# Turning a one-hot gather round in a mixture-of-experts layer: 0/1 matrix stationary, rows moving in two fp32r parts

## The diff under test

The gather is turned round: `M`, now fp32r, is the stationary operand, and the normalised rows move in two fp32r parts, `xhigh` and `xlow`, 512 columns at a time. Sixteen products per pair give the gathered rows, untransposed. ScalarE and VectorE copy one half each to `xg`, and TensorE transposes them in eight steps, placed between the second and third quarter of the down product. The order of work on VectorE in the loop is changed: the hidden rows come after five of the eight additions, and the 0/1 matrix back and the weighing come after the copy of the hidden rows. For the last token tile `x1` is made in two halves, each transposed and copied to `h2T` by itself, both copies on VectorE. The low part of the last tile is now made by VectorE in the middle of the router stage and no longer by GpSimd. `yH` and `yL` move to the place of `h2T`.

```diff
     Pb = at("Pb", [P, 4, KEYS], F32, 144 * KB)
     oTs = at("oTs", [P, SEQ], F32, 156 * KB)
-    xparts = at("xparts", [P, 3, NT, D], BF16, 144 * KB)
+    xhigh = at("xhigh", [P, NT, D], F32R, 144 * KB)
+    xlow = [at(f"xlow{ti}", [P, D], F32R, (160 + 4 * ti if ti < 2 else 176 + 4 * ti) * KB) for ti in range(NT)]
     xin = at("xin", [P, NT + NC, D], F32, 168 * KB)
...
-    xn2 = at("xn2", [P, 2, D], F32, 184 * KB)
 
     acc = at("acc", [P, NT, D], F32, 96 * KB)
     xT = at("xT", [P, KD, P], F32, 112 * KB)
...
-    M = at("M", [P, NT, 2, CAP], BF16, 126 * KB)
+    M = at("M", [P, NT, 2, CAP], F32R, 126 * KB)
     last_rows = at("last_rows", [P, D], F32, 112 * KB)
-    yH = at("yH", [P, D], F32R, 184 * KB)
-    yL = at("yL", [P, D], F32R, 188 * KB)
...
+    yL = at("yL", [P, D], F32R, 132 * KB)
     r_at = [136 * KB]
 
     def rt(name, shape, dt=F32):
...
     onesb = keep("onesb", [P, P], BF16)
+    g1p_at = placed[0]
     g1p = keep("g1p", [P, D], F32)
     g2p = keep("g2p", [P, D], F32)
+    xg = nc.alloc_sbuf_tensor_at("xg", [P, D], F32, offset=g1p_at)
...
             def h2_transposes(ti):
+                if ti == NT - 1:
+                    pe.wait_ge(h2T_a, ti)
+                    pe.wait_ge(h2T_d, ti)
+                    for k in range(KD):
+                        if k % 4 == 0:
+                            pe.wait_ge(x1_ready if k else x1_half, NT if k else 1)
+                        last = tr(PS[:, k // 4, (k % 4) * P:(k % 4 + 1) * P], x1[:, ti, k * P:(k + 1) * P], ident)
+                        if k % 4 == 3:
+                            last.then_inc(h2t_half, 1)
+                    return
                 pe.wait_ge(x1_ready, ti + 1)
                 if ti:
...
                     pe.wait_ge(wr_ready, 1)
-                pe.wait_ge(h2T_a, ti + 1)
-                pe.wait_ge(h2T_d, ti + 1)
+                if ti < NT - 1:
+                    pe.wait_ge(h2T_a, ti + 1)
+                    pe.wait_ge(h2T_d, ti + 1)
                 w = NG + NE
                 for k in range(KD):
+                    if ti == NT - 1 and k % 4 == 0:
+                        pe.wait_ge(h2T_hi if k else h2T_lo, 1)
                     last = mm(PS[:, 2, ti * w:(ti + 1) * w], h2T[:, k, ti * P:(ti + 1) * P], wr[:, k, :],
                               start=(k == 0), stop=(k == KD - 1))
                 last.then_inc(lg_done, 1)
...
 
-            def gather(n, ks=range(KD)):
-
-                if 0 in ks:
+            def gather(n, half, tiles=range(NT)):
+
+                if half == 0:
                     pe.wait_ge(M_ready, n + 1)
-                for k in ks:
-                    for part in range(3):
-                        for ti in range(NT):
-                            last = mm(PS[:, k // 4, (k % 4) * P:(k % 4 + 1) * P],
-                                      xparts[:, part, ti, k * P:(k + 1) * P],
-                                      M[:, ti, :, :].rearrange("p e c -> p (e c)"),
-                                      start=(part == 0 and ti == 0), stop=(part == 2 and ti == NT - 1))
+                for ti in tiles:
+                    lhs = M[:, ti, :, :].rearrange("p e c -> p (e c)")
+                    cols = slice(half * CHUNK, (half + 1) * CHUNK)
+                    mm(PS[:, half, :], lhs, xhigh[:, ti, cols], start=(ti == 0), stop=False)
+                    last = mm(PS[:, half, :], lhs, xlow[ti][:, cols], start=False, stop=(ti == NT - 1))
+                    if ti == NT - 1:
+                        last.then_inc(gx_done, 1)
+
+            def rows_transposes(n):
+
+                pe.wait_ge(xg_lower, n + 1)
+                pe.wait_ge(xg_upper, n + 1)
+                for k in range(KD):
+                    last = tr(PS[:, k // 4, (k % 4) * P:(k % 4 + 1) * P], xg[:, k * P:(k + 1) * P], ident)
                     if k % 4 == 3:
-                        last.then_inc(gx_done, 1)
+                        last.then_inc(xgt_done, 1)
 
             def scatter(s, bank, done, start=True):
...
                     pe.wait_ge(acc_added, it * 8 + 4)
-                    gather(it + 1, range(0, 4))
+                    gather(it + 1, 0)
                     pe.wait_ge(acc_added, it * 8 + 5)
-                    gather(it + 1, range(4, 6))
+                    gather(it + 1, 1, range(0, 2))
                 pe.wait_ge(hid_ready, it + 2)
                 pe.wait_ge(acc_added, it * 8 + 8)
                 for f in range(KF):
                     last = tr(PS[:, 5, f * P:(f + 1) * P], hid[:, f * P:(f + 1) * P], ident)
                 last.then_inc(hidT_done, 1)
                 if more:
-                    gather(it + 1, range(6, KD))
+                    gather(it + 1, 1, range(2, NT))
                 pe.wait_ge(hidT_ready, it + 1)
                 for f in range(KF):
+                    if more and f == 2:
+                        rows_transposes(it + 1)
                     pe.wait_ge(slot_full[8 + f], 16 * it + 16)
                     for n in range(2):
                         for e in range(2):
...
 
+                rows_transposes(it0)
                 with pe.Fori(0, PAIRS - 1) as p:
                     expert_pair(it0 + p)
                 expert_pair(it0 + PAIRS - 1, more=False)
...
                    accum_out=ss[:, S_FFN + ti:S_FFN + ti + 1]).then_inc(ffn_sq, 1)
-                if ti == NT - 1:
-                    h2T_out(ti)
                 act.wait_ge(ffn_rstd, ti + 1)
-                if ti >= 2:
-                    act.wait_ge(rest_ready, ti - 1)
-                fn(xn2[:, ti % 2, :], x1[:, ti, :], ACT.Copy, scale=rstd[:, S_FFN + ti:S_FFN + ti + 1]).then_inc(xn2_ready, 1)
-                act.wait_ge(xn2_ready, ti + 1)
-                fn(xparts[:, 0, ti, :], xn2[:, ti % 2, :], ACT.Copy).then_inc(high_cut, 1)
+                fn(xhigh[:, ti, :], x1[:, ti, :], ACT.Copy, scale=rstd[:, S_FFN + ti:S_FFN + ti + 1]).then_inc(high_cut, 1)
                 if ti + 1 < NT:
                     mix_a(ti + 1)
                     h2T_out(ti)
-                act.wait_ge(rest_ready, ti + 1)
-                fn(xparts[:, 1, ti, :], rest_tmp[:, :], ACT.Copy).then_inc(mid_cut, 1)
 
             act.wait_ge(gdiff, 1)
             fn(gexp[:, :, :], g1t[:, :, :], ACT.Exp).then_inc(gexp_ready, 1)
             act.wait_ge(d21_ready, 1)
             fn(e21[:, :], mt_[:, :], ACT.Exp).then_inc(e21_ready, 1)
 
+            def rows_out(n):
+
+                act.wait_ge(gx_done, n * 2 + 1)
+                fn(xg[:, 0:CHUNK], PS[:, 0, :], ACT.Copy).then_inc(xg_lower, 1)
+
             def xT_upper(n):
 
-                act.wait_ge(gx_done, n * 2 + 2)
+                act.wait_ge(xgt_done, n * 2 + 2)
                 for k in range(4, KD):
                     last = fn(xT[:, k, :], PS[:, 1, (k - 4) * P:(k - 3) * P], ACT.Identity,
                               bias=modcol[:, 2, 0, k:k + 1], scale=modcol[:, 3, 0, k:k + 1])
...
                 if more:
+                    rows_out(it + 1)
                     xT_upper(it + 1)
                 act.wait_ge(scat_done, it * 8 + 8)
                 for n, done in enumerate((y_half, slot_used[11])):
...
+                rows_out(it0)
                 xT_upper(it0)
                 with act.Fori(0, PAIRS - 1) as p:
                     expert_pair(it0 + p)
                 expert_pair(it0 + PAIRS - 1, more=False)
...
             def low_part(ti):
-                dve.wait_ge(mid_cut, ti + 1)
-                tt(xparts[:, 2, ti, :], rest_tmp[:, :], xparts[:, 1, ti, :], ALU.subtract).then_inc(parts_ready, 1)
+
+                dve.wait_ge(ffn_rstd, ti + 1)
+                dve.wait_ge(high_cut, ti + 1)
+                V_.scalar_tensor_tensor(out=xlow[ti][:, :], in0=x1[:, ti, :],
+                                        scalar=rstd[:, S_FFN + ti:S_FFN + ti + 1], in1=xhigh[:, ti, :].bitcast(F32),
+                                        op0=ALU.mult, op1=ALU.subtract).then_inc(parts_ready, 1)
...
@@ -1396,22 +1427,21 @@
                     dve.wait_ge(x1_ready, ti)
                 dve.wait_ge(sum_ready, ti + 1)
                 tt(mixg[:, :], mix_tmp[:, :], g1p[:, :], ALU.mult).then_inc(mixg_ready, 1)
-                if ti:
-                    low_part(ti - 1)
                 dve.wait_ge(mix_rstd, ti + 1)
                 dve.wait_ge(mixg_ready, ti + 1)
-                V_.scalar_tensor_tensor(out=x1[:, ti, :], in0=mixg[:, :],
-                                        scalar=rstd[:, S_MIX + ti:S_MIX + ti + 1], in1=x1[:, ti, :],
-                                        op0=ALU.mult, op1=ALU.add).then_inc(x1_ready, 1)
-                if ti == NT - 1:
+                halves = (slice(0, D),) if ti < NT - 1 else (slice(0, D // 2), slice(D // 2, D))
+                for c_ in halves:
+                    V_.scalar_tensor_tensor(out=x1[:, ti, c_], in0=mixg[:, c_],
+                                            scalar=rstd[:, S_MIX + ti:S_MIX + ti + 1], in1=x1[:, ti, c_],
+                                            op0=ALU.mult, op1=ALU.add
```

(87 more changed lines are left out.)

## The program it belongs to

```python
def hierarchical_moe(h, w_group, b_group, w_router, b_router, w_gate, w_up, w_down):
    g_logits = (h @ w_group + b_group).astype(jnp.float32)
    g_prob = jax.nn.softmax(g_logits, axis=-1)
    g_idx = jnp.argmax(g_logits, axis=-1)
    ...
    top_p, top_i = lax.top_k(e_prob, TOP_K_IN_GROUP)
    weights = g_w * top_p / jnp.sum(top_p, axis=-1, keepdims=True)
    ...
        gate = jnp.einsum('td,edf->tef', hs, w_gate)
        up = jnp.einsum('td,edf->tef', hs, w_up)
        act = jax.nn.silu(gate) * up * cs[..., None]
        return jnp.einsum('tef,efd->td', act, w_down)
```

## The kernel as it stood

| What | Before |
|---|---|
| Time, median of 3 (lowest to highest) | 935.52 us (934.99 to 936.28) |
| The profiled execution: its time, its span | 937.87 us, 936.1 us |
| PE, DVE, ACT, POOL busy | 878.7, 405.2, 255.8, 46.8 us |
| Bytes moved by DMA | 246.68 MB |
| Gather products (L801), whole span | 1536, 93.0 us, 222 ns each |
| Scatter products (L813 and L814), whole span | 272, 110.8 us |
| Gate and up products (L825), down products (L881) | 226.2 us, 113.4 us |
| Weight issues (gate, up, down): number, size | 128 and 128 of 512 KB, 64 of 1024 KB |
| Issue to landing, gate loads, median in 640 to 675 us | 12.7 us |
| Last two pairs: gate product of the last pair | 890.93 to 897.73 us |
| Last pair: down product begins, ends | 911.79, 918.88 us |

### One profiled run, no edit

The page is one execution under the profiler, slowest core; times in us unless marked ns, Lnnn a source line. Parts: engine busy times, 40 slices in busy tenths (PEclk is TensorE's granted clock), DMA queues, the critical chain, the costliest instruction groups (busy, mean ns, idle before and its releaser), DMA issues.

```text
span 936.1 us, 13843 instructions
## 1 busy us (share of the span) xinstructions
PE 878.7 (94%) x5283; PEld 469.3 (50%) x5283; DVE 405.2 (43%) x743; ACT 255.8 (27%) x529; POOL 46.8 (5%) x71
## 2 busy tenths in 40 slices
PE   3999999799999999859999999999999999999996
PEld 2445546555666545445455445544554455445533
DVE  2117444666777613463334433443344334433435
ACT  4034222566666435321110111011101110111002
POOL 2102011000000001130000000000000000000002
PEclk9999999999999999959999999999999999999999
DMA  9986423400000270168999999999999999999982
GB/s 329 384 310 208 151 70 111 179 2 1 1 1 1 91 270 1 47 223 299 355 396 389 396 397 393 390 397 397 391 392 397 397 389 395 397 395 388 397 322 91
DMA packets 104585, 246.68 MB, mean 264 GB/s; under 512 B 5844, under 2 KB 6044, under 8 KB 104552
## 3 DMA queue, kind: packets, MB, share of 16 engines
q1 hardware_dynamic: 103712, 244.36, 69.5%
q0 software_dynamic: 528, 1.28, 0.5%
q10 hardware_dynamic: 312, 0.60, 0.2%
HBM read 244.13 MB, written 2.10 MB: 263 GB/s over the span
## 4 chain that ended last, share of the span: by engine, by line
PE 90%; DVE 4%; ACT 3%; issue 2%; DMA 1%; POOL 0%; SPq 0%; ACTq 0%; DVEq 0%
PE PS L825 24%; PE PS L881 12%; PE PS L801 9%; PE PS L596 6%; PE PS L737 6%; PE PS L511 5%; PE PS L689 4%; PE PS L813 4%; PE PS L814 3%; PE PS L673 3%; PE PS L461 2%; PE PS L654 2%; ACT Pb L1062 2%; PE PS L675 1%; PE PS L655 1%
## 5 line engine op out<-in xcount | busy, mean ns | idle before, releaser
L825 PE MATMUL PS<-slot,xT 128*64 128x512 f32 x1024 | 226.2, 594 | 0.1
L825 PEld LDWEIGHTS PS<-slot,xT 128*64 128x64 f32 x1024 | 72.0, 137 | 142.2 <-issue 142.2
L1515 DVE TENSOR_TENSOR acc<-PS,acc 128x512 f32<-128x512 f32 x128 | 79.3, 682 | 99.6 <-PE PS L814 99.6
L881 PE MATMUL PS<-slot,hidT 128*64 128x512 f32 x512 | 113.4, 595 | 0.8 <-DVE hidT L1525 0.8
L1132 ACT ACTIVATE xT<-PS,modcol 128x128 f32<-128x128 f32 x64 | 24.0, 455 | 260.5 <-PE PS L801 260.5
L801 PE MATMUL PS<-M,xparts 128*128 128x128 bf16 x1536 | 93.0, 222 | 1.5 <-DVE M L1489 1.5
L801 PEld LDWEIGHTS PS<-M,xparts 128*128 128x128 bf16 x1536 | 89.1, 99 | 5.8 <-issue 5.6
L881 PEld LDWEIGHTS PS<-slot,hidT 128*64 128x64 f32 x512 | 35.3, 137 | 66.5 <-issue 64.0
L1530 DVE TENSOR_TENSOR yL<-PS,yH 128x512 fp32r<-128x512 f32 x32 | 22.1, 691 | 102.2 <-ACT yH L1145 100.5
L596 PE MATMUL PS<-win,hT 128*128 128x512 f32 (+1 forms) x160 | 57.7, 511 | 0.0
L1062 ACT ACTIVATE Pb<-PS,nm 128x768 f32<-128x768 f32 (+2 forms) x64 | 52.3, 818 | 19.4 <-DVE nm L1362 18.7
(11 more groups left out here) (217 smaller groups left out, 966.3 us busy)
## 6 DMA issues: line engine op xcount, KB each, us to landing
slot<-in_w_gate SPq DMA_DIRECT2D x128, 512.0 KB, 11.3
slot<-in_w_up SPq DMA_DIRECT2D x128, 512.0 KB, 11.5
slot<-in_w_down SPq DMA_DIRECT2D x64, 1024.0 KB, 11.9
mslot<-in_w_mod SPq DMA_DIRECT2D x12, 2048.0 KB, 10.0
win<-in_w_in SPq DMA_DIRECT2D x8, 768.0 KB, 15.7
wout<-in_w_out SPq DMA_DIRECT2D x1, 4096.0 KB, 12.8
xin<-in_x SPq DMA_DIRECT2D x2, 1024.0 KB, 6.5
x<-in_x SPq DMA_DIRECT2D x1, 2048.0 KB, 7.8
```

Of the source, the lines that this page charges most:

```text
L825: last = mm(PS[CAP * e:CAP * (e + 1), 3 + m, :], xT[:, k, CAP * e:CAP * (e + 1)], slot[j][:, e, k % 4, :], start=(k == 0), stop=(k == KD - 1))
L881: last = mm(PS[CAP * e:CAP * (e + 1), 6 + n, :], hidT[:, f, CAP * e:CAP * (e + 1)], down_slot(4 + f // 2)[:, e, f % 2, n * 512:(n + 1) * 512],
L1515: tt(a, PS[:, (5, 6, 7, 0, 1, 5, 6, 7)[s], :], a, ALU.add).then_inc(acc_added, 1)
```

## Forecast, written ahead of the run

The prediction took both TensorE, busy throughout each pair, and the full DMA transfers to bound the loop. 935.5 us less 8.5 for the loop and 0.7 for the router stage gave about 926.5 us, range 922.5 to 931.5.

## Timing with the edit

Faster: a run takes 1.1% less time than it did.

The changed kernel took 926.36 us (median of 4, 925.45 to 927.49) beside 935.90 us for the kernel before: a ratio of 0.9891, 95% interval 0.9879 to 0.9903, or 9.5 us less.

What follows compares the result with a forecast made beforehand.

Steps and rivals of the forecast that it cites:

- the forecast's 8.5 us for the loop: Loop of expert pairs: 8 to 9 us less, not the 12 TensorE saves, because the transfers do not let all through.
- TensorE's saving per pair: Loop, TensorE: gather products exchanged for fewer products plus transposes, 0.8 us less per pair, 12 us over fifteen gathers.
- The gather's term: Gather in each pair: 96 products, 4.04 and 1.34 us, go; 16 fp32r products of 0.23 us, 3.7 us, come.
- The mis-sized term: New transposes in each pair: eight fp32 transposes at 0.44 us for four add 0.9 us on TensorE.
- No new wait in the loop: Loop: copies to `xg` hide behind the first half of the down product, so TensorE gets no new wait there.
- Transfers that hold back the last pairs: Last pairs: gate loads land near 887 us, gate product over at 889 at the earliest, TensorE begins to wait for weights.
- Router stage: Stage before the loop: savings and added work about cancel, net 0.7 us less.
- Halving the last tile: Router stage: working on the last token tile in halves saves some 1.5 us.
- The comparison beside GpSimd's subtraction: Router stage, VectorE: the comparison that took 1.84 us beside GpSimd's 2.12 us subtraction should fall to about 0.2.
- the low part on VectorE: Router stage: VectorE takes on the last tile's low part, some 1.3 us more.
- The first gather with copies and transposes: Before the first gate product: two copies and the transposes are added, about 1.2 us more.

## Looking back

### Why the prediction was right, and where its steps were wrong

The time came out as forecast, 926.4 us for 926.5. The main cause of the gain is TensorE time taken out of a loop that is bound by TensorE. Each pair of experts went from 31.20 to 30.67 us, and the loop of pairs from 496.1 to 488.2 us, 7.9 us less. The gather itself gave 1.72 us a pair: 96 products with the rows as stationary operand, 5.38 us, became 16 fp32r products of 512 moving columns at 0.23 us, some 3.66 us. The new transposes took 1.17 of it back. The order of work on VectorE had no measurable part: with the old order put back the kernel took 926.2 us. The router stage gave the other 1.4 us in the two profiled executions. That the total came out within 0.2 us is partly luck: the forecast's 8.5 us for the loop was 7.9, its 0.7 us for the router stage was 1.4, and the two misses cancel.

**TensorE's saving per pair: mechanism right, size wrong.** The forecast said 0.8 us a pair, 12 us in fifteen gathers; it was 0.53 and 7.9. The gather's term held (1.7 forecast, 1.72 read). The mis-sized term is the transposes: taken at 0.88 us for eight, from the 0.44 us of four that follow scatter or gather products. Behind an expert product a block of four takes longer. The profile before had such a block, the transposes of the weighed matrix after the gate product, and its chain gives both prices:

```profile
429.90 0.59 PE PS L858 x4
...
445.42 0.44 PE PS L872 x4
```

After, the eight stand at 1.02 us, the 0.88 with that same 0.15 added, and the two parts of the down product at 3.59 and 3.58 us for 7.02 in one piece, another 0.15 us. Cutting a stream of products in two costs on both sides of the cut.

**No new wait in the loop: right.** The copies of the gathered rows hide behind the first half of the down product. VectorE's copy starts at 443.07 and its 0.69 us are long over when the transposes begin at 446.62. The chain of a pair holds nothing but TensorE.

**Transfers that hold back the last pairs: wrong as a cause, right as a floor.** The forecast held that the transfers let only 8 to 9 of TensorE's 12 us through, and that TensorE would begin to wait for weights. It did not: with a sixth of the bytes taken from each pair after the first, the kernel took 926.7 us, no less than with all of them, and the changed kernel's trace has no wait of TensorE for a weight load in the loop. But the floor is where it was put. With 1.7 us of gate product left out in each pair, 27 us in all, the time was 926.2 us, unchanged, with waits for the up loads of 38.1 us in the records of TensorE's weight loads and 13.1 in those of its products, which overlap in time. The loop of that run took 487.3 us (418.08 to 905.39), 8.8 less than before the change, where the forecast had put the limit at 8 to 9. With the transfers lightened as well the time was 899.6 us. So the two limits lie almost on top of each other, 488.2 and 487.3 us for the loop. Issues on the weight queue after show how near:

```profile
422.48 6.45 SPq L407 DMA_DIRECT2D slot<-in_w_gate  x8
...
698.70 15.05 SPq L407 DMA_DIRECT2D slot<-in_w_gate  x8
...
826.40 15.05 SPq L407 DMA_DIRECT2D slot<-in_w_gate  x8
...
858.98 15.05 SPq L407 DMA_DIRECT2D slot<-in_w_gate  x8
```

From 698.70 on the queue no longer waits for a slot, and a pair's issues take 31.9 us ((826.40 - 698.70) / 4; odd and even pairs alternate between 32.6 and 31.3), while TensorE goes through one in 30.67. The lead built up in the first pairs melts. The last gate load was issued at 873.0 us and landed 11.2 us later, at 884.2; the product comes to its part at about 885.7 (the 880.56 of its start and the 5.15 us that three quarters of it take). So some 1.5 us of lead were left. Before the change the last gate load was issued at 876.7 us and landed at 888.2; the forecast had 889 from a median of 12.7 us that it took as the most (its own 877.6 and 12.7 give 890.3). Its total for the loop came out near because a saving sized too large, 12 us, was cut by a limit that did not act, to nearly what TensorE really saved. The Trainium skill, "DMA: Bandwidth & Descriptors", section "Where 436 GB/s comes from", puts the limit of a core's reads from memory at about 358 GB/s; this trace, with one core at work, holds 394 GB/s over whole pairs, so here the measurement decides.

**Router stage: right in sign, half the size.** Forecast were 0.7 us less, read 1.4. Halving the last tile: 1.5 forecast, 1.38 read from `x1` to the scaled logits, of which `x1` in halves is 0.53 (in one piece again that stretch was 6.97 us for 6.44). The comparison beside GpSimd's subtraction fell from 1.84 to 0.17 us, as forecast, and the low part on VectorE took 1.28 for the 1.3. The first gather with copies and transposes cost 1.55 us more for the 1.2. It does not run at the loop's price. In both kernels the granted clock had fallen to 0.50 (1.2 GHz) while TensorE waited for the last tile, and it rose to 1.00 only 4 to 5 us into this gather, so the gather took 6.07 us (411.16 to 417.23) for 3.66 in the loop, and 7.51 for 5.38 before. What was overlooked is 1.06 us ahead of all this: GpSimd's small scaling for the inverse root took 1.25 us while VectorE subtracted a whole tile for the old low part, and 0.19 us with that subtraction gone from there. The same pairing was in the trace twice, and the forecast saw only one. That the neighbour's work lengthened it is read from the overlap in both places, not from a run that put it back alone. How much the stage gives depends on where in it the clock falls and rises: from the last tile's `mix_tmp` to the first gate product it took 29.41 us before and 28.04 after, and 27.03 to 27.95 in five further traces that leave this stage as the change made it.

### What to carry to other kernels

Where a stage has both TensorE and the transfers full, compare what a pair needs of each (here 30.7 and 31.9 us) and where the lead stands at the end; then lighten either alone, and both. Here each alone brought nothing and both brought 27 us, so the next gain in this loop must come from the bytes and the products at once. And take the price of a small block of transposes from a place in the trace where it follows the same kind of product, adding what the break costs the stream around it.

### What was not expected of the hardware

- The products of the two experts of a pair, each on 64 columns of the array, run side by side. A gate product with eight of the second expert's 16 records left out took 6.86 us for 6.87; with two whole parts left out, both experts', the same number of records took 5.15 us. Work left out of one half alone brought no time. The Trainium skill, "TensorEngine Tiling (Array Packing)", section "Key Properties", says that different tiles of the array can load and multiply in parallel; the two runs agree.
- Transposes directly behind such a product took 0.59 us for four, behind a full-width product 0.44.
- GpSimd and VectorE seem to have held each other up, in both directions. In the kernel before, a comparison on VectorE, which took 0.17 us in the changed kernel beside nothing but a GpSimd memset, began at 406.66 and ended at 408.50, when GpSimd's subtraction (406.35, 2.12 us) was over; a scaling on GpSimd, 0.19 us in the changed kernel, began at 395.95 and ended at 397.20, when VectorE's subtraction (395.93, 1.22 us) was over. The Trainium skill, "SBUF — State Buffer", section "SBUF: two separate sides", says that the two engines share a pair of ports, and that when a VectorE operation with two SBUF inputs meets a GpSimd one that reads SBUF, the first to start holds the pair for its whole instruction while the other waits; the ends of these four rows agree, and so does the comparison that a memset did not lengthen.
- Attention, which the change does not touch, was 1.1 us longer in the profiled execution of the kernel before, with a mean granted clock of 0.88 from 176 to 190 us for 1.00 after: it fell to 0.50 (1.2 GHz) at about 177 us, after a microsecond in which TensorE was busy for 0.08, and was back at 1.00 before 181. The changed kernel with eight records of each gate product left out, work that comes far behind this stretch, had 0.76 there. So a difference of that size between two single traces, away from the change, need not have a cause in the code.
